# Mixer stages: eighteen pairs of projections a layer as 512-column products, and a merged sum kept by rows

### What does this kernel compute?

```python
proj = jnp.einsum('bsd,dc->bsc', h, w_in[layer])
(rq, rk, rv, rg, hq, hf, hi, hg, sq, sk, sv, ga, gb, gc) = jnp.split(proj, split_points, axis=-1)
...
y_a = (jax.nn.silu(rg) * rms_norm(retention(r_q, r_k, r_v))) @ ret_w_out[layer]
y_b = (jax.nn.silu(hg) * h_o) @ hgrn_w_out[layer]           # h_o: gated linear recurrence, normed
y_c = swa_with_sinks(sq, sk, sv, sinks[layer]) @ swa_w_out[layer]
merged = sigmoid(ga) * y_a + sigmoid(gb) * y_b + sigmoid(gc) * y_c
h = layer_norm(DN_ALPHA * h + merged @ w_o[layer], ln_mix_g[layer], ln_mix_b[layer])
```

### Which lines change?

The value units, the tanh gates, the output projections of all three branches and the last projection are taken in pairs of 512 features, token by feature: 18 wide pairs in a layer. A wide pair holds its two weight units as two halves of the contraction (the weights are packed so ahead of the launch), and one PSUM bank for each half of the tokens. The first unit of a pair starts both banks, the second completes bank 0 and then bank 1. Gates and outputs alternate by pairs instead of by units. The sum `merged` is token by feature; TensorE turns it by 16 transposes a layer into four PSUM banks, from which ScalarE and VectorE make its high and low parts. The other 26 units of a layer are as before.

```diff
+WIDE = tuple(u for first, end in ((RV, HF), (HI, RG), (GA, HGATE), (GB, UNITS)) for u in range(first, end, 2))
...
-            i = (u - first) // 2
-            return outs[out + i] if (u - first) % 2 else w[gate + i]
+            i = 2 * ((u - first) // 4) + (u - first) % 2
+            return outs[out + i] if (u - first) // 2 % 2 else w[gate + i]
...
+    merged_bank = lambda j, a: ps[:, 4 + 2 * j + a, :]
+    merged_part = lambda part, j, a: part[:, 4 * j:4 * j + 4, P * a:P * a + P]
+    wide_region = lambda u, a: ps[:, (wide_pair(u) + a) % 2, :]
...
+            def turn_merged(j):
+                for a in range(2):
+                    pe.wait_ge(added.sem, added.base + 5 + 2 * j + a)
+                    for m in range(4):
+                        at = 2 * GW * j + P * m
+                        last = nc.tensor.transpose(merged_bank(j, a)[:, P * m:P * m + P], merged_rows[:, a, at:at + P], c.ident)
+                    last.then_inc(rows_turned.sem, 1)
+
+            def wide_product(u):
+
+                first, out = u == wide_pair(u), out_unit(u)
+                parts = held if out else ours
+                w = [m.rearrange("p (k f) -> p k f", f=2 * GW) for m in (weight_high[u % 3], weight_low[u % 2])]
+                for a in range(2):
+                    if u == WO and a == 1:
+                        turn_merged(1)
+                    if first:
+                        wait_taken(pe, u - 2 + a)
+                    if u in (WO, WO + 1):
+                        pe.wait_ge(merged_low.sem, merged_low.base + 2 * (u - WO) + a + 1)
+                    for k in range(4):
+                        at = k if first else 4 + k
...
+                        last = three_passes(nc, wide_region(u, a), [m[:, at, P * a:P * a + P] for m in parts],
+                                            [m[:, k, :] for m in w], first and k == 0, not first and k == 3)
+                    if a == 0 and not first:
+                        last.then_inc(half_made.sem, 1)
+                last.then_inc(made.sem, 1)
...
-            def last_product():
...
             for u in range(UNITS):
-                if u < UNITS - 1:
-                    product(u)
-                else:
-                    last_product()
+                product(u)
+                if u == SO + 2:
+                    turn_merged(0)
...
+            def unload_wide(u):                # ScalarE
+
+                for a in range(2):
+                    if a == 0:
+                        act.wait_ge(half_made.sem, half_made.base + WIDE.index(u) + 1)
+                    else:
+                        act.wait_ge(made.sem, made.base + u + 2)
...
+                    nc.scalar.activation(flat(gate[n]), wide_region(u, a), ACT.Tanh, scale=0.5).then_inc(taken.sem, 1)
...
+            def merged_split(j):               # ScalarE
+                for a in range(2):
+                    act.wait_ge(rows_turned.sem, rows_turned.base + 2 * j + a + 1)
+                    nc.scalar.activation(merged_part(ours[0], j, a), merged_bank(j, a).rearrange("p (m t) -> p m t", m=4),
+                                         ACT.Copy, scale=0.5).then_inc(merged_high.sem, 1)
...
-                u = UNITS - 1                  # VectorE, add_last(t)
-                dve.wait_ge(made.sem, made.base + u + t + 1)
-                xg = c.x[:, t, GW * (u - WO):GW * (u - WO) + GW]
+                u = UNITS - 2
+                if t:
+                    dve.wait_ge(made.sem, made.base + UNITS)
+                else:
+                    dve.wait_ge(half_made.sem, half_made.base + len(WIDE))
+                xg = c.x[:, t, 2 * GW:4 * GW]
...
-                next_norm.partial(dve, t, u - WO)
+                for q in (2, 3):
+                    next_norm.partial(dve, t, q)
...
+            def add_wide(u):                   # VectorE
...
+                        nc.vector.scalar_tensor_tensor(out=weight if branch else rows, in0=weight, scalar=1.0,
+                                                       in1=wide_region(u, a), op0=ALU.add, op1=ALU.mult)\
+                            .then_inc(taken_dve.sem, 1)
+                        if branch:
+                            wait_taken(dve, u + a)
+                            nc.vector.tensor_tensor(rows, rows, weight, ALU.add).then_inc(added.sem, 1)
...
             for u in range(UNITS):             # VectorE
+                early = out_unit(u) is not None and u != wide_pair(u)
+                if early:
+                    unload(u)
                 if u + 2 < UNITS:
                     make_low(u + 2)
...
-                if not by_scalar(u):
+                if not by_scalar(u) and not early:
                     unload(u)
```

More of the change, by code:

```diff
@@ L1123, in even_stage @@
         c, "gm_masked", "gm_var_made", "gm_root_made", "gm_normed", "gm_mixed", "gm_made", "gm_high", "gm_low")
-    scored, biased, exped, weighted, probs, probs_taken, attended, att_high, att_low, gates_turned, gates_ready, u_ready = signals(
+    scored, biased, exped, weighted, probs, probs_taken, attended, att_high, att_low, rows_turned, gates_ready, u_ready = signals(
         c, "scored", "biased", "exped", "weighted", "probs_turned", "turned_taken", "attended", "cat_high",
-        "cat_low", "gates_turned", "gates_ready", "u_ready")
+        "cat_low", "rows_turned", "gates_ready", "u_ready")
     used = {r: (EVEN_UNITS + 2 - n) // 3 for n, r in enumerate(c.raw_order)}
@@ L1230, in gates_turn @@
                                                 c.ident[0:GATES, 0:GATES], start=(n == 0), stop=(n == 1))
-                last.then_inc(gates_turned.sem, 1)
+                last.then_inc(rows_turned.sem, 1)
             def out(n, bank, tiles=range(TT), pairs=range(2)):
@@ L1429, in gates @@
             def gates():
-                act.wait_ge(gates_turned.sem, gates_turned.base + 1)
+                act.wait_ge(rows_turned.sem, rows_turned.base + 1)
                 nc.scalar.activation(c.vtm[:, :, 768:768 + GATES],
@@ L1698, in even_stage @@
         s.advance(32)
-    for s in (filled, hidden, pe_taken, gelued, second, kept, rotated, ready, masked, var_made, root_made, gates_turned,
+    for s in (filled, hidden, pe_taken, gelued, second, kept, rotated, ready, masked, var_made, root_made, rows_turned,
               gates_ready, u_ready):
@@ L2372, in weight_unit, with wide_pair @@
         if first <= u < first + 8:
-            i = (u - first) // 2
-            return outs[out + i] if (u - first) % 2 else w[gate + i]
+            i = 2 * ((u - first) // 4) + (u - first) % 2
+            return outs[out + i] if (u - first) // 2 % 2 else w[gate + i]
+def wide_pair(u):
+    return next((w for w in WIDE if w <= u < w + 2), None)
 def out_unit(u):
     for branch, first in enumerate((GA, GB)):
-        if first <= u < first + 8 and (u - first) % 2:
-            return branch, (u - first) // 2
-    return (2, u - SO) if SO <= u < WO else None
+        if first <= u < first + 8 and (u - first) // 2 % 2:
+            return branch, (u - first) // 4
+    return (2, (u - SO) // 2) if SO <= u < WO else None
 def mixer_stage(c, norm, next_norm, layer, decay, cos, sin, causal, reset, mask, sinks, raw_bounds, bound, rest, norm_gain, then):
@@ L2424, in mixer_stage @@
     ahead = Ahead(c, then, used) if then is not None else None
-    bound_made, swapped, x_half = signals(c, "bound_diff_made", "k_swapped", "x_half_final")
+    bound_made, swapped, x_half, half_made = signals(c, "bound_diff_made", "k_swapped", "x_half_final", "unit_made")
+    rows_turned, = signals(c, "rows_turned")
+    merged_rows = c.merged.rearrange("p a n -> p (a n)").rearrange("p (t d) -> p t d", t=TT)
+    merged_bank = lambda j, a: ps[:, 4 + 2 * j + a, :]
+    merged_part = lambda part, j, a: part[:, 4 * j:4 * j + 4, P * a:P * a + P]
     flat = lambda m: m.rearrange("p a n -> p (a n)")
@@ L2429, in mixer_stage @@
     hg_gates = [gate[2], gate[3], gate[0], gate[1]]
-    last_region = lambda t: ps[:, 1 + t, 0:GW]
+    wide_region = lambda u, a: ps[:, (wide_pair(u) + a) % 2, :]
     region = lambda u: ps[:, u % 2, :].rearrange("p (a t) -> p a t", a=2)
@@ L2439, in scalar_count @@
         return sum(by_scalar(n) for n in range(u + 1))
-    next_norm.x_at = lambda t, q, half=x_half, rows=taken_dve, at=(x_half.base, taken_dve.base + UNITS - scalar_count(UNITS - 1)): (
-        (half.sem, at[0] + 1) if t == 0 and q == 3 else (rows.sem, at[1] - 3 + q))
+    next_norm.x_at = lambda t, q, half=x_half, rows=taken_dve, at=(x_half.base, taken_dve.base + UNITS - 1 - scalar_count(UNITS - 1)): (
+        (half.sem, at[0] + 1) if t == 0 and q >= 2 else (rows.sem, at[1] - (0 if q >= 2 else 2 - t)))
     def wait_taken(eng, u):
@@ L2505, in _ @@
             norm.tensor(pe)
+            def turn_merged(j):
[4 more added lines that the diff above has]
+                        last = nc.tensor.transpose(merged_bank(j, a)[:, P * m:P * m + P], merged_rows[:, a, at:at + P], c.ident)
+                    last.then_inc(rows_turned.sem, 1)
```

(125 more changed lines are left out.)

### What does the profiler show before the change?

How to read it: one execution, slowest core, us unless ns; L and a number is a source line. 1 busy time by engine, 2 the same in 40 slices (tenths; PEclk the granted TensorE clock), 3 DMA queues, 4 the chain that set the end, 5 groups by cost and what they waited for, 6 DMA issues and landing times.

```text
span 3066.7 us, 45780 instructions
## 1 busy us (share of the span) xinstructions
PE 2982.3 (97%) x18258; PEld 2610.0 (85%) x18258; DVE 2356.7 (77%) x2826; ACT 1817.0 (59%) x2208; POOL 126.8 (4%) x71
## 2 busy tenths in 40 slices
PE   8999999999899999999999999999999999999998
PEld 7887788887688899999888999987888888888886
DVE  6667677988766767566767675668999999999998
ACT  4447445443444556564444565638777877877876
POOL 0010000004200101010001010100000000000000
PEclk9999999999999999999999999999999999999999
DMA  5553454553355544435555444458999999999996
GB/s 208 191 206 114 182 180 176 186 186 109 110 186 202 197 153 164 156 138 188 184 192 181 160 154 157 141 201 334 359 362 357 363 353 357 371 357 359 371 354 240
DMA packets 98984, 700.75 MB, mean 228 GB/s; under 512 B 11248, under 2 KB 11760, under 8 KB 15344
## 3 DMA queue, kind: packets, MB, share of 16 engines
q1 hardware_dynamic: 98800, 698.21, 61.9%
HBM read 693.97 MB, written 1.05 MB: 227 GB/s over the span
## 4 chain that ended last, share of the span: by engine, by line
PE 90%; DVE 6%; ACT 2%; issue 1%; DMA 0%; SPq 0%; DVEq 0%; ACTq 0%
PE ps L1087 65%; PE ps L1058 12%; PE ps L1066 6%; DVE weight_low L882 1%; PE ps L3588 1%; DVE work L2220 1%; PE ps L2632 0%; PE ps L3613 0%; PE ps L2653 0%; PE ps L2642 0%; ACT weight_high L834 0%; PE ps L3364 0%; DVE weight_low L2192 0%; PE ps L2593 0%; PE ps L2560 0%
## 5 line engine op out<-in xcount | busy, mean ns | idle before, releaser
L1087 PE MATMUL ps<-weight_high,act_parts 128*128 128x256 f32 (+1 forms) x1984 | 504.0, 341 | 7.4 <-DVE act_parts L2254 2.3
L1087 PE MATMUL ps<-act_parts,weight_high 128*128 128x256 f32 x2624 | 483.0, 286 | 5.7 <-DVE act_parts L503 2.9
L1058 PE MATMUL ps<-act_parts,weight_high 128*128 128x512 f32 x1760 | 461.2, 394 | 9.6 <-DVE act_parts L373 4.8
L2924 DVE TENSOR_TENSOR weight_low<-ring,weight_high 128x2048 fp32r<-128x2048 f32 x122 | 279.6, 2292 | 232.7 <-PE ps L1087 222.4
L1087 PEld LDWEIGHTS ps<-act_parts,weight_high 128*128 128x128 f32 x2624 | 409.4, 192 | 15.0 <-issue 8.0
L1087 PEld LDWEIGHTS ps<-weight_high,act_parts 128*128 128x128 f32 x1984 | 344.9, 191 | 53.5 <-issue 7.7
L1058 PEld LDWEIGHTS ps<-act_parts,weight_high 128*128 128x128 f32 x1760 | 317.7, 189 | 73.1 <-issue 8.6
L1087 PE MATMUL ps<-act_parts,weight_low 128*128 128x256 f32 x1312 | 371.7, 283 | 0.0
L1087 PE MATMUL ps<-weight_low,act_parts 128*128 128x256 f32 (+1 forms) x992 | 335.2, 338 | 0.0
L3486 DVE TENSOR_TENSOR weight_low<-ring,weight_high 128x1024 fp32r<-128x1024 f32 x224 | 272.1, 1225 | 19.9 <-ACT weight_high L3478 9.1
L3486 DVE TENSOR_TENSOR weight_low<-ring_more,weight_high 128x1024 fp32r<-128x1024 f32 x224 | 269.1, 1223 | 20.2 <-ACT weight_high L3478 16.3
(11 more groups left out here) (466 smaller groups left out, 5648.2 us busy)
## 6 DMA issues: line engine op xcount, KB each, us to landing
ring<-in_l_moe_up SPq DMA_DIRECT2D x110, 1024.0 KB, 5.7
ring_more<-in_l_moe_down SPq DMA_DIRECT2D x110, 1024.0 KB, 5.8
ring<-in_l_w_in SPq DMA_DIRECT2D x92, 1024.0 KB, 4.8
vtm<-in_l_moe_gate SPq DMA_DIRECT2D x55, 1024.0 KB, 6.3
merged<-in_l_moe_gate SPq DMA_DIRECT2D x55, 1024.0 KB, 6.3
ring<-in_l_ffn_down SPq DMA_DIRECT2D x52, 1024.0 KB, 4.8
ring<-in_l_ffn_up SPq DMA_DIRECT2D x35, 1024.0 KB, 4.8
ring_more<-in_l_ffn_gate SPq DMA_DIRECT2D x32, 1024.0 KB, 4.8
```

The costliest lines, as they stand in the source:

```text
L1058: return c.nc.tensor.matmul(c.ps[:, bank, :], still, c.act[:, k, :, :].rearrange("p s t -> p (s t)"), start=k == 0, stop=k == KD - 1, skip ...
L1087: ins = nc.tensor.matmul(out, still[a], moving[b], start=first and n == 0, stop=last and n == 2, skip_group_check=True)
L2924: nc.vector.tensor_tensor(weight_low[u % 2], raws[u % 2], weight_high[u % 3].bitcast(F32), ALU.subtract).then_inc(low.sem, 1)
```

### How fast was the old version?

| | before |
|---|---|
| median of 3 runs | 3068.21 us (3064.97 to 3069.49) |
| the profiled execution: its own time / its span | 3068.87 us / 3066.7 us |
| granted TensorE clock, mean | 0.991 |
| TensorE matmul busy | 2982.3 us (97%), 18258 matmuls |
| TensorE weight load busy | 2610.0 us (85%) |
| VectorE busy | 2356.7 us (77%), 2826 instructions |
| ScalarE busy | 1817.0 us (59%), 2208 instructions |
| chain that ended last | TensorE 90%, VectorE 6%, ScalarE 2%, issue 1% |
| first mixer stage | about 1023 to 1439 us |
| second mixer stage | about 1635 to 2050 us |

### Faster or slower?

About level: a run takes 0.12% more time than it did.

| | before | after |
|---|---|---|
| median of 22 runs each | 3068.47 us (3064.97 to 3071.28) | 3071.44 us (3066.26 to 3078.80) |
| ratio | | 1.0012, 95% interval 1.0007 to 1.0018 |
| the profiled execution: its own time / its span | 3068.87 / 3066.7 us | 3074.45 / 3072.6 us |
| granted TensorE clock, mean | 0.991 | 0.988 |
| TensorE matmul busy | 2982.3 us, 18258 matmuls | 2974.5 us, 16562 matmuls |

The change makes the kernel slower by 0.12%, a small difference, but one clear of zero by its interval. 1,700 matmuls fewer take only 8 us off TensorE's busy time, and both mixers are longer than before.

What follows compares the result with a forecast made beforehand. The prediction took TensorE, almost all matmuls, to set the time in the two mixer stages. Its terms, 22 + 2 - 4.6 - 1.5 = 18 us less, gave 3050 us, range 3044 to 3058.

Steps and rivals of the forecast that it cites:

- A pair of units costs 10.9 us instead of 11.5 us: Mixer stages: a wide pair does 96 matmuls' work in 48, saving 0.61 us; 36 pairs save 22 us.
- The wait of the merged operand goes: At the merged product, the 1.1 us wait for the operand's late last quarter goes, twice: 2 us saved.
- 16 transposes a layer cost 4.6 us in all: Added transposes of the merged sum, with slower first matmuls behind interruptions: 2.3 us a layer, 4.6 us in all.
- The wider end of a mixer: Last half of x is 512 columns with two statistics: about 0.3 + 0.44 us before the norm, twice, 1.5 us.
- The shorter slack costs nothing: Emptying a bank within 2.7 us instead of 5.8 costs nothing, as an unload takes 0.6 to 0.7 us.
- The strongest way to the other side: Unloads behind weight splits, scans or attention work: TensorE waits about 0.7 us at all 36 pairs, eating 25 us; 3074 us.
- the class within 0.2%: Whole kernel's time within 0.2% of before: chance 0.06, beside 0.9 for faster by over 0.2% and 0.04 for slower.

### Why was the prediction wrong?

The prediction said 3050 us, 18 us less than before; it came out at 3071.4 us, 3.0 us more, a ratio of 1.0012 (1.0007 to 1.0018). The main cause: where the unload of a wide pair's bank stands behind other work in the fixed order of VectorE or ScalarE, TensorE now waits. These waits are 15.6 us in the two mixers (behind their first products), where the old kernel waited 1.6 us, and the lower clock behind three of them takes 6.4 us more in the profiled execution.

- *A pair of units costs 10.9 us instead of 11.5 us, 22 us over 36 pairs.* Right. 36 matmuls of 512 columns take 8.19 us, 227 ns each; between attention work a unit takes 5.66 us, not 5.94 us. The Trainium skill, page "TensorE: Matmul & The Clock Gate", section "Back-to-back issue gap", gives N / 2.4 + 2.5 ns for the gap of a single matmul, 216 ns and 109 ns here, and adds that at large N, in a stream, it counts too much. The traces do not agree: they have 227 and 120 ns, about 11 ns more than the formula at both widths. One wide matmul for two narrow ones saves 2 x 120 - 227 = 13 ns, close to these 11 ns and the formula's 2.5.
- *The wait of the merged operand goes, 2 us.* The wait for its last quarter, 0.8 us in each mixer by the profile, went. Waits of 1.2 and 1.3 us for the unload ahead of unit 58 took its place, since ScalarE made the high part of the sum behind that of unit 59's weights, which waited for its DMA. Net +0.9 us instead of -2.
- *16 transposes a layer cost 4.6 us in all.* They cost 0.87 us for eight, 3.5 us in all for 32: the price of a slow first matmul behind them did not come.
- *The wider end of a mixer costs 1.5 us.* From the start of VectorE's last addition to the first transpose behind it, the second mixer takes 3.08 us instead of 2.43 us: 0.65 us, twice 1.3 us. Right.
- *The shorter slack costs nothing, since an unload takes 0.6 to 0.7 us and the bank used at once was filled 2.7 us earlier.* This is the step that failed. It compared the length of the unload with the slack, and never its place in the engine's order. At three places other work stands ahead of it. The unload that unit 28 needs stands behind a low part, the scans and the differences of the recurrence, 8.2 us of VectorE in the first mixer: waits of 3.7 and 2.4 us. With the other two places mended the kernel takes 3061.9 us; with the scans left out as well these waits are 0.2 us each, and it takes 3054.0 us. The unload that unit 60 needs stands behind the low part of the last unit's weights, which itself waits for unit 59 to end, so that the 2.7 us head start of the bank is thrown away: 3.2 us twice. The diff shows it: the unload was put ahead of the low part for the branch outputs alone. With it put ahead there too, and nothing else, the kernel takes 3064.2 us, 7.2 us less than with the change. With the third place (ahead of unit 58, the high part of the sum made before that of unit 59's weights) mended as well it takes 3061.9 us. The first mixer's last wait, 0.6 us ahead of unit 18, stands in the trace behind a high part of weights that waited 4.7 us for its DMA; it was not tried.
- *The strongest way to the other side: 0.7 us at every one of 36 pairs, 3074 us.* The kind of cause was right, the form and the size were not: most pairs have no such wait, seven of the 36 have one of 0.6 to 3.7 us, and they come to 15.6 us and not 25 us. That the measured 3071.4 us is near 3074 is in part luck, since the clock, which this way did not count either, makes up for a part of the waits that did not come. (By the prediction's own terms the way gives 3075.5 us: it eats 25.2 us of a gain of 24.) The measured change, 0.12%, falls into the class within 0.2%, which had a chance of 0.06: together with the 0.04 for slower, far too little for an unload that stands in line.
- *The clock was no term of the sum.* This is the second thing that the sum left out. In the profiled execution it is 0.83 and 0.82 in the two windows of 5 us from 1425 us on, where it was 1.00 before, right behind the 3.2 us wait; 36 matmuls take 10.04 us in the first mixer and 11.18 us in the second instead of 8.19 us, and 48 matmuls behind the 2.4 us wait in the second take 12.74 us instead of 11.17 us: 6.4 us. With the 3.2 us wait taken away it is 1.00 in those two windows with the same wide matmuls. The Trainium skill tells of a kernel like this, page "TensorE: Matmul & The Clock Gate", section "A second HAM failure mode: psum-queue depth-cycling": brief idling between groups of matmuls makes the clock go up and down. The traces agree in that these slow stretches stand behind waits for a bank, with clocks of 0.83 and 0.82; here the waits are few and long, for the engine that empties the bank.

The sum with the measured terms: -22 for the matmuls, +14.0 for the waits (15.6 - 1.6), +3.5 for the transposes, +1.3 for the end of the mixers is -3.2 us. In the profiled executions the two mixers are 4.5 us longer than before. Of the 7.7 us between, 6.4 us are the three slow stretches; 1.3 us stay open. The spans of the two profiles differ by 5.9 us; the other 1.4 us lie outside the mixers. The median over all executions, +3.0 us, leaves 6 us for the clock, which no trace of those executions can show one by one. What speaks for it: of the 22 executions of the changed kernel the 13 with a mean granted clock of 0.990 or more take 3066.3 to 3072.0 us, the nine with 0.989 or less 3072.7 to 3078.8 us. With a clock of 0.990 or more, near the 0.991 of before, none is under 3066 us, so the clock alone does not account for the missing gain. With the waits at all three places gone (the scans left out) the kernel takes 14.5 us less than before, where the terms without any wait give 17.2 us (22 - 3.5 - 1.3); 2.7 us of the gain are missing, a part of them at the start of its second mixer, where the clock is 0.70 in the first 5 us and was 1.00 before.

### What carries over to other kernels?

When a change shortens the time in which a buffer must be emptied, write down for each such buffer what stands ahead of the unload in its engine's order, and when the last of that work is released; the length of the unload says little. A wait of 2 to 4 us costs its length and, in some profiles, 1.6 to 3.0 us of lower clock behind it. Moving the work that is in the way can load another engine just as tightly: with the second scans and their preparation one unit earlier, the wait went from VectorE to ScalarE, and the kernel took 3071.8 us, no less than with the change.

### What did the runs show of the hardware that was not expected?

The granted clock falls towards its lower level behind a wait in some profiles and not in others, at the same place and behind the same wait. The 48 matmuls behind the wait ahead of unit 28 take 11.17 us in the profile of the change, with a clock of 1.00 from 1205 to 1215 us, and 13.78 us in that of the kernel with the last pair's unload moved, with 0.58 and 0.74 in the same two windows; the wait is 3.7 us in both. So a gain counted from one place's clock is not to be relied on: of 6 us hoped for from that move, 0.8 us came. The times also spread more widely with the change, over 12.5 us in 22 executions against 6.3 us in 22 before. With the waits at two of the places gone they spread over 4.0 us, but in 10 executions only.
